# Joined norms, moved modulation rows and a reordered end of the experts, with the first two expert places refilled in quarters

### What does this kernel compute?

```python
# first block: retention, conv-FFN, stick-breaking attention, conv-FFN
for i in range(DEPTH):
    x = x + (_retention if i % 2 == 0 else _stick_breaking)(_rmsnorm(x, g), w_in, w_out)
    x = x + _conv_ffn(_rmsnorm(x, ffn_norm[i]), ffn_w_up[i], ffn_conv_w[i], ffn_conv_b[i], ffn_w_down[i])
x = _rmsnorm(x, final_norm)
# second block
mod = jax.nn.silu(c) @ w_ada[l] + b_ada[l]                    # 1024 -> 6 * 1024
shift1, scale1, gate1, shift2, scale2, gate2 = jnp.split(mod, 6, axis=-1)
hn = rms_norm(x, g_norm1[l]) * (1.0 + scale1) + shift1
proj = hn @ w_in[l]                                           # q, k, v, o, 8 gate columns, q_a, k_a, v_a
x = x + gate1 * (jnp.concatenate([h_m, h_a], axis=-1) @ w_out[l])
hn2 = rms_norm(x, g_norm2[l]) * (1.0 + scale2) + shift2
x = x + gate2 * hierarchical_moe(hn2, ...)                    # 32 experts, 2 per token
return rms_norm(x, g_final)
# one expert: (silu(xb @ w_gate[e]) * (xb @ w_up[e])) @ w_down[e]
```

### What does the change do?

It has four parts.

1. The join of the norms. The square sums of x and of x times the final gain are taken in one pass; both root factors come out of one square root and one reciprocal, and the factor is applied in the transposing product, whose right side is a diagonal matrix. The shifted parts follow each other column group by column group. The gate products come after the first wide half, in four column groups of TensorE, and their sum and the forget rows after the next two. The scaling of x itself moves to ScalarE, off that sequence. The router's shift sums on VectorE move behind the residual.
2. The modulations. Three blocks instead of two are on VectorE beside the retention's output projection, six on TensorE, three instead of four beside the first down-projection; the two places for their weights swap.
3. The end of the experts. The loop runs 10 pairs and four more are written out; in the last two pairs gate and up of pair 15 stand before down of pair 14, in the products and in the order of the tiles, and both pairs' down tiles come in halves. The last pair has buffers of its own. The last norm works on both token tiles at once, the gain multiplied in ahead, tile 0 scaled on ScalarE and tile 1 on VectorE.
4. The first two expert places. The gate product of pair 0 signals after a quarter and after a half of its depth; the two down tiles that go into its places are loaded as two quarters and a half, each with its own transfer.

```diff
@@ -210,7 +210,9 @@
         gates = sb("gates", [P, 2, D])
         ARENA = 14912 + NCONST - NKEPT
         with ExitStack() as moved:
-            moved.enter_context(nc.sbuf_tensor("pad0", [P, 1152], F32))
+            moved.enter_context(nc.sbuf_tensor("pad0", [P, 640], F32))
+            last_selT = moved.enter_context(nc.sbuf_tensor("last_selection_turned", [P, T], F32R))
+            moved.enter_context(nc.sbuf_tensor("pad4", [P, 256], F32))
             selT = moved.enter_context(nc.sbuf_tensor("selection_turned", [P, T], F32R))
             moved.enter_context(nc.sbuf_tensor("pad1", [P, 1024], F32))
             y_hi = moved.enter_context(nc.sbuf_tensor("y_high", [P, D], F32R))
...
@@ -354,16 +356,43 @@
                     if t == NT - 1:
                         last.then_inc(norm_tr, 1)
 
-        def norm_act(act, r):
-
-            s, whole, tile = norm_src[r][0]
+        def two_norms_act(act):
+
             nc.scalar.activation(credit[:, 7:8], const[:, 0:1], ACT.Sqrt)
             for t in range(NT):
-                act.wait_ge(s, whole if t else whole - tile)
-                nc.scalar.activation(xn[:, t, :], x[:, t, :], ACT.Square,
+                act.wait_ge(x_new, update(3) - 2 + 2 * t)
+                nc.scalar.activation(norm_squares[:, 2 * t, :], x[:, t, :], ACT.Square,
                                      accum_out=stat[:, t:t + 1]).then_inc(norm_ss, 1)
-            act.wait_ge(norm_ms, r + 1)
-            nc.scalar.activation(stat[:, 4:6], stat[:, 2:4], ACT.Sqrt).then_inc(norm_sd, 1)
+                act.wait_ge(norm_ms, LATE + t + 1)
+                nc.scalar.activation(norm_squares[:, 2 * t + 1, :], xn[:, t, :], ACT.Square,
+                                     accum_out=stat[:, 32 + t:33 + t]).then_inc(norm_ss, 1)
+            act.wait_ge(norm_ms, LATE + NT + 1)
+            nc.scalar.activation(stat[:, 40:44], stat[:, 36:40], ACT.Sqrt).then_inc(norm_sd, 2)
+
+        def two_norms_rows(dve, t):
+
+            dve.wait_ge(row_in, 16)
+            dve.wait_ge(x_new, update(3) - 2 + 2 * t)
+            nc.vector.tensor_tensor(xn[:, t, :], x[:, t, :], rowv[:, :], ALU.mult).then_inc(norm_ms, 1)
+
+        def two_norms_dve(dve, link):
+
+            dve.wait_ge(norm_ss, NT * LATE + 3)
+            nc.vector.tensor_scalar(stat[:, 36:38], stat[:, 0:2], 1.0 / D, EPS, ALU.mult, ALU.add)
+            link(nc.vector.tensor_scalar(stat[:, 34:36], stat[:, 0:2], EPS / D, EPS * EPS, ALU.mult, ALU.add))
+            dve.wait_ge(norm_ss, NT * LATE + 4)
+            nc.vector.scalar_tensor_tensor(out=stat[:, 38:40], in0=stat[:, 32:34], scalar=1.0 / D, in1=stat[:, 34:36],
+                                           op0=ALU.mult, op1=ALU.add).then_inc(norm_ms, 1)
+            dve.wait_ge(norm_sd, LATE + 2)
+            link(nc.vector.reciprocal(stat[:, 44:48], stat[:, 40:44]))
+            for t in range(NT):
+                last = nc.vector.tensor_scalar(norm_diag[:, t, :], ident, stat[:, 46 + t:47 + t], None, ALU.mult)
+            last.then_inc(norm_xn, NT)
+
+        def two_norms_rest(act):
+
+            for t in range(NT):
+                nc.scalar.activation(x[:, t, :], xn[:, t, :], ACT.Identity, scale=stat[:, 44 + t:45 + t]).then_inc(x_new, 1)
 
         def norm_dve(dve, link, r):
             dve.wait_ge(norm_ss, NT * (r + 1))
@@ -386,16 +415,15 @@
             for _ in range(n):
                 nc.tensor.matmul(ps[:, bank, 0:cols], ident, const[:, 0:cols], start=True, stop=True)
 
-        def norm_pe(pe, r, turns=0):
-
-            n = N_TR[r]
-            idle_turns(turns)
-            pe.wait_ge(norm_xn, LATE + NT * (n - LATE + 1))
+        def two_norms_pe(pe):
+
+            idle_turns(6)
+            pe.wait_ge(norm_xn, LATE + NT)
             for j in range(4):
                 for k in (2 * j, 2 * j + 1):
                     for t in range(NT):
-                        last = nc.tensor.transpose(ps[:, j, (k % 2) * T + t * P:(k % 2) * T + (t + 1) * P],
-                                                   xn[:, t, k * P:(k + 1) * P], ident)
+                        last = nc.tensor.matmul(ps[:, j, (k % 2) * T + t * P:(k % 2) * T + (t + 1) * P],
+                                                xn[:, t, k * P:(k + 1) * P], norm_diag[:, t, :], start=True, stop=True)
                 last.then_inc(norm_tr, 1)
 
...
@@ -421,47 +449,46 @@
         def split_norm(eng, r, which):
...
                 for k in (2 * j, 2 * j + 1):
                     src = ps[:, j, (k % 2) * T:(k % 2 + 1) * T]
                     if which == 0:
-                        last = nc.scalar.activation(hT[:, k, :], src, ACT.Identity, scale=g[:, k:k + 1],
-                                                    bias=b[:, k:k + 1])
+                        last = nc.scalar.activation(hTh[:, k, :], src, ACT.Identity, scale=g[:, k:k + 1])
                     else:
-                        last = nc.vector.tensor_scalar(hT[:, k, :], src, g[:, k:k + 1], b[:, k:k + 1],
-                                                       ALU.mult, ALU.add)
-                last.then_inc(norm_hv if which else norm_ha, 1)
+                        last = nc.vector.scalar_tensor_tensor(
+                            out=hTl[:, k, :], in0=src, scalar=g[:, k:k + 1], in1=hTh[:, k, :].bitcast(F32),
+                            op0=ALU.mult, op1=ALU.subtract)
+                last.then_inc(norm_lo if which else norm_hi, 1)
+
+        def shifted_evict(eng, j):
+
+            n, (_, g, b) = N_TR[5], norm_src[5]
+            eng.wait_ge(norm_tr, 4 * n + j + 1)
+            for k in (2 * j, 2 * j + 1):
+                src = ps[:, j, (k % 2) * T:(k % 2 + 1) * T]
+                if j % 2 == 0:
+                    last = nc.scalar.activation(hT[:, k, :], src, ACT.Identity, scale=g[:, k:k + 1], bias=b[:, k:k + 1])
+                else:
+                    last = nc.vector.tensor_scalar(hT[:, k, :], src, g[:, k:k + 1], b[:, k:k + 1], ALU.mult, ALU.add)
...
@@ -678,10 +708,10 @@
         hff = carve(0, FP, T)
         cv = carve(5632, 2, C)
         us = carve(16448, 2, C)
-        ada_w = [carve(6656, 4, C), gates[:, :, :].rearrange("p a (b n) -> p (a b) n", n=C)]
+        ada_w = [gates[:, :, :].rearrange("p a (b n) -> p (a b) n", n=C), carve(6656, 4, C)]
         ada_acc = carve(8704, 12 * C)
         NB = 12
-        ADA_ROWS, ADA_PE = 2, 6
+        ADA_ROWS, ADA_PE = 3, 6
         ADA_AT = (0, 1, 2, 3, 6, 7, 8, 9, 4, 5, 10, 11)
         msum = hT[:, 4:8, :].rearrange("p a b -> p (a b)")
         cvec = hT[:, :, :].rearrange("p a b -> p (a b)")[:, 0:KD * 32].rearrange("p (c m) -> p c m", m=32)
...
@@ -794,6 +830,7 @@
         HOMES = (8, 7, 2, 0, 1, 6, 3, 4, 5, 9)
         NS, TURN = len(HOMES), 5
         TILES = 3 * NE
+        LAST = {88: 90, 89: 91, 90: 92, 91: 93, 92: 88, 93: 89}
         r_in, t_lg, t_rank, t_flag, t_top, t_exp = (sem("t_" + n) for n in ("router_in", "logits", "rank", "flag", "top", "exp"))
         m_s, m_sw, m_ga, m_xa, m_xv, m_gu, m_si, m_h, m_ht, m_hc, m_tr, m_sct, m_swt, m_dn, m_half, m_y, m_ya, m_yv, m_fin = (
             sem("m_" + n) for n in ("select", "select_w", "gathered", "xg_a", "xg_v", "gate_up",
...
@@ -875,15 +921,26 @@
                 dst, src, done = expert_tile(N, i)
                 sp.dma_start(dst[:, :, :], src).then_inc(done, 16)
 
-            def last_downs(r):
-                N = TILES * (r + 1) - 2
+            def two_halves(N, first):
                 for e in range(2):
                     s, value, _ = used(N + e - NS)
                     sp.wait_ge(s, value)
                     dst, src, _ = expert_tile(N + e)
-                    sp.dma_start(dst[:, 0:2, :], src[:, 0:2, :]).then_inc(half_in[e], 16)
+                    sp.dma_start(dst[:, 0:2, :], src[:, 0:2, :]).then_inc(first[e], 16)
                 for e in range(2):
                     dst, src, done = expert_tile(N + e)
+                    sp.dma_start(dst[:, 2:4, :], src[:, 2:4, :]).then_inc(done, 16)
+
+            def first_downs():
+                for quarter in range(2):
+                    sp.wait_ge(m_half, quarter + 1)
+                    for e in range(2):
+                        dst, src, _ = expert_tile(NS + e)
+                        sp.dma_start(dst[:, quarter:quarter + 1, :], src[:, quarter:quarter + 1, :]).then_inc(half_in[e], 16)
+                for e in range(2):
+                    s, value, _ = used(e)
+                    sp.wait_ge(s, value)
+                    dst, src, done = expert_tile(NS + e)
                     sp.dma_start(dst[:, 2:4, :], src[:, 2:4, :]).then_inc(done, 16)
 
             for N in range(len(AHEAD), NS):
@@ -900,26 +957,29 @@
                 dst, src, done = expert_tile(N)
                 sp.dma_start(dst[:, :, :], src).then_inc(done, 16)
...
-                last_downs(r)
-
-            expert_pass(0, NS)
+                        expert_load(first + m, i)
+                for n in range(first + 6 * TURN * trips, TILES * (r + 1) - 4):
+                    expert_load(n)
```

(264 more changed lines are left out.)

187 lines of the change are left out of this document (97 added, 90 removed).

### Where does the old version spend its time?

The page is one execution under the profiler, slowest core; times in us unless marked ns, Lnnn a source line. Parts: engine busy times, 40 slices in busy tenths (PEclk is TensorE's granted clock), DMA queues, the critical chain, the costliest instruction groups (busy, mean ns, idle before and its releaser), DMA issues.

```text
span 1374.6 us, 19509 instructions
## 1 busy us (share of the span) xinstructions
PE 1330.6 (97%) x7924; PEld 979.6 (71%) x7924; DVE 768.7 (56%) x1357; ACT 559.5 (41%) x851; POOL 33.3 (2%) x54
## 2 busy tenths in 40 slices
PE   8999899999998999999999999999999999999996
PEld 8988578999786898899988787864544454445442
DVE  5754567878787544698875777852222222223222
ACT  4444645555554377565554654641111111111111
POOL 2000000000001000000000000000000000000000
PEclk9999999999999999999999999999999999999998
DMA  9557256778865553255655463389999999999994
GB/s 346 187 196 265 101 171 202 264 241 282 305 247 199 171 180 123 71 185 183 244 189 185 167 241 126 123 367 385 428 429 426 429 428 429 428 428 428 429 428 190
DMA packets 112724, 372.73 MB, mean 271 GB/s; under 512 B 4476, under 2 KB 64156, under 8 KB 99984
## 3 DMA queue, kind: packets, MB, share of 16 engines
q1 hardware_dynamic: 104784, 344.07, 65.0%
q0 software_dynamic: 7872, 27.76, 5.9%
HBM read 370.75 MB, written 1.05 MB: 270 GB/s over the span
## 4 chain that ended last, share of the span: by engine, by line
PE 81%; DMA 8%; DVE 7%; ACT 3%; issue 1%; DVEq 0%; SPq 0%; ACTq 0%
PE ps L1470 13%; PE ps L632 13%; PE ps L594 8%; PE ps L595 8%; PE ps L596 8%; PE ps L1491 7%; PE ps L1452 4%; PE ps L609 3%; PE ps L611 3%; PE ps L610 3%; DMA ring<-in_w_expert_up_dram 3%; DMA arena<-in_w_expert_up_dram 3%; DVE w_low L531 2%; PE ps L1497 2%; DMA ring<-in_ret_w_in_dram 1%
## 5 line engine op out<-in xcount | busy, mean ns | idle before, releaser
L531 DVE TENSOR_TENSOR w_low<-ring,w_high 128x1024 fp32r<-128x1024 f32 x264 | 311.4, 1221 | 128.2 <-ACT w_high L523 127.9
L523 ACT ACTIVATE w_high<-ring 128x1024 fp32r<-128x1024 f32 x264 | 264.9, 1052 | 204.4 <-PE ps L632 89.9
L594 PE MATMUL ps<-h_high,w_high 128*128 128x256 f32 x1088 | 311.6, 286 | 4.2 <-DVE w_low L531 2.7
L595 PE MATMUL ps<-h_low,w_high 128*128 128x256 f32 x1088 | 307.7, 283 | 0.0
L596 PE MATMUL ps<-h_high,w_low 128*128 128x256 f32 x1088 | 307.6, 283 | 0.0
L594 PEld LDWEIGHTS ps<-h_high,w_high 128*128 128x128 f32 x1088 | 208.4, 192 | 15.7 <-issue 7.2
L595 PEld LDWEIGHTS ps<-h_low,w_high 128*128 128x128 f32 x1088 | 208.6, 192 | 0.0
L596 PEld LDWEIGHTS ps<-h_high,w_low 128*128 128x128 f32 x1088 | 208.5, 192 | 0.0
L1470 PE MATMUL ps<-ring,arena 128*64 128x512 f32 x608 | 176.6, 594 | 2.1 <-DMA arena<-in_w_expert_gate_dram 1.2
L1470 PEld LDWEIGHTS ps<-ring,arena 128*64 128x64 f32 x608 | 57.4, 137 | 110.6 <-issue 110.6
L632 PE MATMUL ps<-w_high,h_high 128*128 128x512 f32 x304 | 95.5, 395 | 4.5 <-DVE h_low L547 3.6
(11 more groups left out here) (362 smaller groups left out, 1674.6 us busy)
## 6 DMA issues: line engine op xcount, KB each, us to landing
ring<-in_ffn_w_up_dram SPq DMA_DIRECT2D x44, 1024.0 KB, 7.7
ring<-in_w_expert_up_dram SPq DMA_DIRECT2D x20, 2048.0 KB, 22.3
ring<-in_w_expert_down_dram SPq DMA_DIRECT2D x18, 2048.0 KB, 26.0
ring<-in_w_expert_gate_dram SPq DMA_DIRECT2D x18, 2048.0 KB, 23.7
ring<-in_ret_w_in_dram SPq DMA_DIRECT2D x11, 2048.0 KB, 8.1
arena<-in_w_expert_gate_dram SPq DMA_DIRECT2D x11, 2048.0 KB, 27.4
ring<-in_ffn_w_down_dram SPq DMA_DIRECT2D x10, 2048.0 KB, 9.0
arena<-in_w_expert_down_dram SPq DMA_DIRECT2D x9, 2048.0 KB, 23.6
```

Of the source, the lines that this page charges most:

```text
L523: nc.scalar.activation(hi, raw, ACT.Copy).then_inc(hi_done, 1)
L531: last = eng.tensor_tensor(lo, raw, hi.bitcast(F32), ALU.subtract)
L594: nc.tensor.matmul(o, hi, hTh[:, k, :], start=(k == 0), stop=False)
L595: nc.tensor.matmul(o, hi, hTl[:, k, :], start=False, stop=False)
```

### How fast was the old version?

| | |
|---|---|
| Time, median of 3 | 1377.75 us (1376.3 to 1378.11) |
| Profiled execution: time | 1376.63 us |
| Profiled execution: span | 1374.6 us |
| PE busy in the span | 1330.6 us (97%) |
| PEld / DVE / ACT busy | 979.6 / 768.7 / 559.5 us |
| Chain that ended last | PE 81%, DMA 8%, DVE 7%, ACT 3% |
| 900 to 925 us: PE busy, DMA rate | 23.72 us, 429 GB/s |
| 925 to 930 us: PE busy, DMA rate | 5.00 us, 121 GB/s |
| 930 to 1330 us: PE busy, DMA rate | 397.55 us, 427 GB/s |
| 1330 to 1353 us: PE busy, DMA rate | 20.34 us, 418 GB/s |

### What happened to the run time?

Faster: a run takes 1.1% less time than it did.

The changed kernel takes 1362.28 us (median of 4 runs, 1359.97 to 1362.71) against 1377.83 us beside it (1376.3 to 1378.11): ratio 0.9886, 95% interval 0.9869 to 0.9903, faster by 13 to 18 us. The profiled execution took 1362.35 us, with a span of 1360.5 us against 1374.6 us.

What follows compares the result with a forecast made beforehand. TensorE, 97% busy, was taken to set the time almost everywhere, so gains lie where it stands still. Terms -5.5 + 0.5 - 6 - 3.5 - 1.5 = -16 gave 1361.8 us, range 1357 to 1368.5 us.

Steps and rivals of the forecast that it cites:

- The modulation rows: End of the first down-projection: with one block moved to the retention, TensorE's 6.1 us wait for VectorE shrinks, about 5.5 us less.
- the eight additional steps: VectorE beside the retention's projection: the added steps should fit into its free time, with 0.5 us allowed for them.
- One root instead of two: Join of the norms: the transposes after the second down-projection should start 3.5 us earlier.
- The rest of the join: Before the first wide product: following group by group and gate products in four column groups save about 2.5 us.
- The new order of the last two pairs: End of the experts: fills TensorE's gate tile wait and its stand between last up and down products, some 3.5 us.
- The quarters: Weight stream stall near 925 us: closing it gains 4 to 5 us of DMA, but by itself near nothing in time.
- The last norm side by side: Last norm: handling both token tiles at once instead of tile 1 after tile 0 saves about 1.5 us.
- What was feared on the other side: Added steps and moved branch hold TensorE up, weight stream takes the join's gain: about 1381 us; chance of slower 0.03.

### Why was the prediction right in sum, and where its steps were off?

The kernel became about 15.5 us faster (1377.83 to 1362.28 us), 1361.8 us had been predicted. The main cause is the front of the program, where one wait of TensorE for VectorE is gone and the stretch of the norms, in which it has no product of use to do, is shorter: the first gate product of the experts starts at 910.3 instead of 922.1 us, 11.8 us of the 14.1 us that the two profiled executions differ by. Moving modulation rows alone gave 6.6 us (4.3 to 8.9), joining the norms alone 6.5 us (4.1 to 8.8); by their traces 7.2 and 5.1 us. The expert stage, from that product to the end, gave only 2.3 us.

- **The modulation rows, predicted 5.5 us less 0.5 us: too small.** TensorE had waited 6.1 us for VectorE, which waited 4.3 us for weights of rows it no longer has at that place. The wait is gone, and the prediction left out the clock: after standing still since about 428.7 us TensorE ran at 0.53 of full speed to about 438 us, and the 16 transposes took 3.39 instead of 2.20 us. With this the part gives 6.7 us in the changed kernel, net of about 0.7 us that the eight additional steps cost beside the retention, where 0.5 us had been allowed (TensorE waits 0.87 instead of 0.42 us there, and goes on at 221.55 instead of 220.89 us).
- **One root instead of two, predicted 3.5 us: right.** 9.40 us between the down-projection and the first transpose became 5.95 us.
- **The rest of the join (following group by group, gate products in four column groups), predicted 2.5 us: 1.6 us.** The gate products shrank as thought, from 3.61 to 1.07 us. The step missed that the product with a diagonal matrix, which applies the factor on the way, takes 3.84 us where the plain transposes of the same 16 pieces took 1.97 us.
- **The new order of the last two pairs, predicted 3.5 us: near nothing by itself.** This step failed. The prediction took the waits for weights at the end as places that an order could fill, and thought them confined to the last pair, while they begin at 1286 us, two pairs ahead of it. They are the sign of the limit: TensorE needs 27.4 us for a pair, and the pair's 12.6 MB at 428 GB/s take 29.4 us, so it eats up the lead of its loaded tiles and then goes at the pace of the stream: in the old kernel 29.5 us lie between the gate products of the last two pairs. With the order alone the kernel took 1375.68 us against 1376.41 us (ratio 0.9985 to 1.0005), and TensorE waited 5.5 us for weights in the last two pairs; VectorE began to work on the last pair's down product 438.1 us into the stage in either order. With a quarter of each refilled gate tile not loaded, the stage from the first gate product to the end took 448.0 us in the old order and 445.4 us in the new one: the stream costs the old kernel 4.5 us. The order fills the 1.9 us for which TensorE waited for VectorE and ScalarE in the last pair (1.2 and 0.7 us) and is worth 2.1 us there, which the stream hides.
- **The quarters, predicted near nothing: about 2 us.** This is the same failed step from its other side: what starts the stream earlier helps where the stream sets the end. Without them the changed kernel took 1364.87 instead of 1362.28 us, its stage 452.0 instead of 450.2 us. But the stall of about 4 us that they close (270 instead of 428 GB/s for 10 us) is not won either: most is given back within 40 us, as the half-megabyte transfers go slower (315 and 325 GB/s from 914 to 920 us), and the loads for the next places are given out no earlier than without the quarters. What is left of the lead is about 0.9 us at the gate product of the last pair but one; it grows to 1.9 us at the last pair's down product, and why is open. A slow clock behind that gate product, in the one profiled execution without the quarters, is not the reason: the kernel with the new end alone kept the full clock there and was as late.
- **The last norm side by side, predicted 1.5 us: 0.3 us, 0.1 to 0.5 us over the traces.** Between the last squares and the root stands a load of ScalarE's tables, 1.28 us at 1353.56, which the old kernel did not have there; another of the same length stands ahead of the first square. With the end of the pass put ahead of the branch again both loads vanish, but the first square starts 0.6 us later, which is put down to the branch and not shown by the trace, and the stretch takes 14.04 us either way. By the Trainium skill (ScalarE activation tables: per-element evaluation and per-set limits, section "Table sets in the compiler and the runtime") the back end places table loads per block; the trace agrees, as the loads appear exactly with the branch in front. By the Trainium skill (ScalarE: Activation LUTs, section "What ACT_TABLE_LOAD costs") a load is about 1283 ns, and a drain of about 1380 ns is added to it at every switch; the trace has 1.28 us for the load and no drain on either side of it: the first square starts 0.02 us behind the load, which starts 0.02 us behind the instruction ahead of it.

So the sum was right by luck, because the misses mostly cancel: the front gave 0.8 us more than was predicted for it (11.8 against 11), the quarters about 2 us more, the order and the last norm over 4 us less. In the traces that makes 14.1 us against the 16 that were predicted; the medians differ by 15.5 us, as the profiled execution of the old kernel was 1.2 us below its median. What was feared on the other side, that the added steps and the moved branch hold TensorE up, cost 0.7 us at the steps and nothing that can be seen at the branch (1361.4 us with it put back).

### What carries over to other kernels?

A wait for a transfer near the end of a long stage is the place where the slower stream shows, not the place where it can be mended: compare the bytes of a round at the measured rate with the compute time of a round first, and if the transfers are slower, only fewer bytes or an earlier start help, and an order on the compute side is hidden. An idle stretch in front of TensorE is worth more than its length when the granted clock falls behind it, so look at the clock of the window after it. Before a branch is moved on ScalarE, look where the table loads will land.

### What did the runs show of the hardware that was not expected?

- Loads of 0.5 MB in rows of 4 KB, four behind one another, ran at 315 and 325 GB/s in two windows of 3 us while the DMA engines were 91% and 97% busy; the 2 MB loads in the same kernel run at 428 GB/s.

```profile
914.00:917.00 3.00, 3.00 (x16) 0.86 (x12) 0.00 (x0) 0.00 (x0) 0.00 (x0) 1.00 0.91 315
917.00:920.00 3.00, 3.00 (x16) 1.05 (x16) 0.76 (x2) 0.60 (x1) 0.00 (x0) 1.00 0.97 325
```

- After about 2 us in which TensorE stood still, its granted clock once fell to 0.53 for some microseconds (1294 to 1298 us without the quarters) and twice did not (1.98 us of waiting at 1293.89 in the changed kernel, and 2.41 us at the same product with the new end alone). The gate product behind the wait took 8.8 us at the lower clock and the usual 7.1 us in the changed kernel.
